# Attention steps spread over the input and output projections of a hybrid decoder mixer

**Profile.** One profiled execution on the slowest core, in us unless ns is written; L12 is line 12 of the kernel. 1 busy time (PEld: TensorE's weight loads), 2 busy tenths in 40 slices (PEclk: granted clock), 3 DMA queues, 4 the chain that ended last, 5 costly groups with the idle time before them and its releaser, 6 DMA issues.

```text
span 1489.4 us, 19263 instructions
## 1 busy us (share of the span) xinstructions
PE 1468.1 (99%) x6898; PEld 1220.0 (82%) x6898; DVE 1144.0 (77%) x940; ACT 946.4 (64%) x832; POOL 56.1 (4%) x79
## 2 busy tenths in 40 slices
PE   7999999999999999999999999999999999999998
PEld 5888888888888878888888888888888888888886
DVE  4565455555566688888888889888888888888887
ACT  5435443443534477777777777777777777777774
POOL 2002000000010000000000000000000000000000
PEclk9969999999996999999999999999999999999999
DMA  9726565555530379999999999999999999999994
GB/s 357 218 84 174 187 199 182 196 190 177 176 123 29 127 278 377 375 372 390 381 318 389 378 360 397 366 342 387 380 371 363 392 376 323 392 370 352 411 399 160
DMA packets 194875, 440.06 MB, mean 295 GB/s; under 512 B 7208, under 2 KB 9504, under 8 KB 194704
## 3 DMA queue, kind: packets, MB, share of 16 engines
q1 hardware_dynamic: 191088, 426.40, 78.5%
q0 software_dynamic: 3744, 13.08, 3.7%
HBM read 433.16 MB, written 6.29 MB: 295 GB/s over the span
## 4 chain that ended last, share of the span: by engine, by line
PE 94%; DMA 3%; DVE 2%; ACT 1%; issue 0%; SPq 0%; DVEq 0%
PE bank L387 28%; PE bank L389 28%; PE bank L388 28%; DMA raw<-in_w_in 3%; PE bank L1550 2%; PE bank L1435 1%; DVE wlo L354 1%; PE bank L1503 1%; PE bank L1378 1%; PE bank L1446 1%; PE bank L1669 0%; PE bank L1668 0%; ACT whi L349 0%; PE bank L1341 0%; PE bank L1312 0%
## 5 line engine op out<-in xcount | busy, mean ns | idle before, releaser
L354 DVE TENSOR_TENSOR wlo<-raw,whi 128x2048 fp32r<-128x2048 f32 (+1 forms) x404 | 922.1, 2286 | 217.9 <-ACT whi L349 217.6
L349 ACT ACTIVATE whi<-raw 128x2048 fp32r<-128x2048 f32 (+1 forms) x404 | 773.2, 1915 | 397.9 <-PE bank L389 386.2
L387 PE MATMUL bank<-whi,xTh 128*128 128x512 f32 (+1 forms) x1360 | 534.6, 393 | 6.6 <-issue 4.0
L389 PE MATMUL bank<-whi,xTl 128*128 128x512 f32 (+1 forms) x1360 | 527.3, 388 | 0.0
L388 PE MATMUL bank<-wlo,xTh 128*128 128x512 f32 (+1 forms) x1360 | 526.4, 387 | 0.0
L387 PEld LDWEIGHTS bank<-whi,xTh 128*128 128x128 f32 x1360 | 255.9, 188 | 60.0 <-issue 4.7
L389 PEld LDWEIGHTS bank<-whi,xTl 128*128 128x128 f32 x1360 | 255.7, 188 | 53.6
L388 PEld LDWEIGHTS bank<-wlo,xTh 128*128 128x128 f32 x1360 | 256.1, 188 | 49.9
L387 PE MATMUL bank<-whi,gTh 128*128 128x512 f32 x544 | 212.6, 391 | 0.0
L389 PE MATMUL bank<-whi,gTl 128*128 128x512 f32 x544 | 211.8, 389 | 0.0
L388 PE MATMUL bank<-wlo,gTh 128*128 128x512 f32 x544 | 211.7, 389 | 0.0
(11 more groups left out here) (225 smaller groups left out, 628.5 us busy)
## 6 DMA issues: line engine op xcount, KB each, us to landing
raw<-in_expert_w SPq DMA_DIRECT2D x336, 1024.0 KB, 6.8
raw<-in_ffn_w SPq DMA_DIRECT2D x42, 1024.0 KB, 5.0
raw<-in_w_in SPq DMA_DIRECT2D x16, 1024.0 KB, 5.6
raw<-in_w_out SPq DMA_DIRECT2D x8, 1024.0 KB, 8.7
big<-in_cmp_w POOLq DMA_DIRECT2D x4, 1024.0 KB, 8.9
ct<-in_consts SPq DMA_DIRECT2D x1, 1373.0 KB, 14.9
raw<-in_w_in SPq DMA_DIRECT2D x2, 560.0 KB, 17.6
x<-in_x SPq DMA_DIRECT2D x1, 1024.0 KB, 5.1
```

What stands on the lines that cost most here:

```text
L349: nc.scalar.activation(u.hi[:, 0:n], u.raw[:, 0:n], ACT.Copy).then_inc(s_hi, 1)
L354: nc.vector.tensor_tensor(u.lo[:, 0:n], u.raw[:, 0:n], u.hi[:, 0:n].bitcast(F32), ALU.subtract).then_inc(s_lo, 1)
L387: nc.tensor.matmul(o, xh, wh, start=start, stop=False)
L389: return nc.tensor.matmul(o, xl, wh, start=False, stop=stop)
```

**Timings so far.**

| | us |
|---|---|
| time, median of 3 runs (1477.87 to 1485.78) | 1478.57 |
| the profiled execution, its own time | 1491.32 |
| its span in the profile | 1489.4 |
| TensorE products busy | 1468.1 (99%) |
| VectorE busy | 1144.0 (77%) |
| ScalarE busy | 946.4 (64%) |
| mean granted TensorE clock | 0.979 |

**Reference program.**

```python
proj = hn @ w_in                      # 1024 x 2188, hn = rms_norm(x)
(q, kc, vc, ks, vs, kw, vw, gt, u, v, pin, bg, cg, hin) = jnp.split(proj, offs, axis=-1)
ya = nsa_mixer(...)                   # compressed, selected and window attention, 4 heads of 64
yb = sgu_mixer(u, v, ...)             # u * (tril(w_s) @ rms_norm(v) + b)
yc = pool_mixer(pin, ...)             # (windowed mean - pin) @ w * scale
yd = shortconv_mixer(bg, cg, hin, w)  # bg * conv3(cg * hin)
y = rms_norm([ya | yb | yc | yd])     # 256 columns each, normalised each by itself
x = x + y @ w_out                     # 1024 x 1024
x = x + ffn(rms_norm(x))
```

**Patch.** The three-pass products, the small products and the attention stay as they are; their order and their buffers change.

- The block of 140 columns is the seventh unit of the input projection and no longer the ninth.
- After input unit 6 come the pooling bands and the compression products, after unit 7 the transposes of queries and keys, inside unit 8 the gating product.
- The output projection is cut into parts of one or two of its chunks of 128 rows, and these stand between the steps of attention. The order of its units is changed (`OUT`).
- `keep_warm` is no longer called in the mixer.
- Gating and pooling results are normalised and transposed first, then convolution, then attention; before, the first three went together.
- VectorE takes the operand rests (`split_lo`) of the first four chunks ahead of the score maxima of step 1 (`scores(1)`), and the rests of two more behind them.
- The first unit of the feed-forward weights is rounded and its rest taken within the attention, and the operand behind the mixer has a list of its own on ScalarE (`operand_after_mixer`).
- `qT`, `dlt` and two of the convolution's inputs lie in the buffers `gTh` and `gTl`, free at that time; PSUM banks are given out anew.

```diff
-OUT_HALF = (1, 0, 0, 1)
+OUT = ((0, 1), (1, 1), (0, 0), (1, 0))
+PROB_BANKS = ((4,), (4, 7), (4,), (4, 5))
+SCORE_BANKS = ((0,), (6, 7), (5,), (6, 7))
+ATTN_OUT = ((6, 0), (6, 256), (5, 0), (6, 0))
+IN_UNITS = ((0, 0), (0, 1), (1, 0), (1, 1), (2, 0), (2, 1), (4, 0), (3, 0), (3, 1))
+IN_BLOCKS = (0, 1, 2, 4, 3)
+IN_USED = (2, 4, 6, 7, 9)
...
-        zk = [xn[:, :, 0:GW], xn[:, :, GW:2 * GW], xn[:, :, 3 * GW:4 * GW]]
+        zs = nc.alloc_sbuf_tensor_at("zs", [P, 2, NT, GW], F32, offset=gTl_at)
+        zk = [zs[:, 0], zs[:, 1], pr[:, :, CG:CG + GW]]
...
-        qT = pr[0:HD, :, CG:CG + 2 * GW].rearrange("p t (i s) -> p t i s", i=2)
-        dlt = pr[HD:P, :, CG:CG + 2 * GW].rearrange("p t (i s) -> p t i s", i=2)
+        gq = nc.alloc_sbuf_tensor_at("gq", [P, 2, 2, S], F32, offset=gTh_at)
+        qT, dlt = gq[0:HD], gq[HD:P]
...
```

TensorE's new function for a part of the output projection, and its new order from the end of the input projection on:

```diff
+                def out_part(n, chunks, first=False, last=False, ends=False):
+
+                    u, (b, h) = Unit(WOUT[L] + n), OUT[n]
+                    pe.wait_ge(s_lo, u.n + 1)
+                    wh = u.hi[:, :].rearrange("p (c n) -> p c n", c=4)
+                    wl = u.lo[:, :].rearrange("p (c n) -> p c n", c=4)
+                    for c in chunks:
+                        pe.wait_ge(xTl_ready, turned(k, c))
+                        j = c - 4 * h
+                        for t in range(NT):
+                            mm = three_passes(bank[2 * b + t][:, :], xTh[:, c, t * P:(t + 1) * P], xTl[:, c, t * P:(t + 1) * P],
+                                              wh[:, j, :], wl[:, j, :], first and c == chunks[0], last and c == chunks[-1])
+                    if ends:
+                        mm.then_inc(used, 1)
...
+                pe.wait_ge(qkT_ready, 3 * (L + 1))
+                pe.wait_ge(pr_ready, 10 * (L + 1))
+                scores(0)
...
+                turn_y(k, Y_ORDER[0:4], 6 * L + 2)
+                scores(1)
...
+                pe.wait_ge(mix_done, 6 * L + 6)
+                pe.wait_ge(a_max, 4 * L + 1)
+                out_part(0, (4, 5), first=True)
...
+                turn_probs(0)
+                pe.wait_ge(xTl_ready, turned(k, Y_ORDER[3]))
+                turn_y(k, Y_ORDER[4:6], 6 * L + 4)
+                out_part(2, (2, 3))
+                pe.wait_ge(a_max, 4 * L + 2)
+                attend(0)
+                out_part(0, (6, 7), ends=True)
...
+                out_part(1, (4, 5), first=True)
...
+                turn_probs(1)
+                pe.wait_ge(co_done, 2 * L + 2)
+                scores(2)
+                pe.wait_ge(a_done, 4 * L + 1)
+                attend(1)
+                out_part(1, (6, 7), ends=True)
+                pe.wait_ge(a_done, 4 * L + 2)
+                scores(3)
+                turn_probs(2)
+                attend(2)
+                out_part(3, (2,))
+                pe.wait_ge(a_done, 4 * L + 3)
+                turn_probs(3)
+                out_part(3, (3,))
+                attend(3)
+                turn_y(k, Y_ORDER[6:8], 6 * L + 6)
+                out_part(2, (0, 1), last=True, ends=True)
+                out_part(3, (0,))
+                turn_x(3 * L + 2, 0)
+                out_part(3, (1,), last=True, ends=True)
...
-                attend(0, lambda: scores(2))
-                attend(1, lambda: scores(3))
-                pe.wait_ge(zero_ready, 1)
-                pe.wait_ge(mix_done, 6 * (L + 1))
-                attend(2, lambda: keep_warm(3, 1))
-                keep_warm(4, 1)
-                attend(3, turn_others)
```

VectorE's new order in the same stretch (with parts left out):

```diff
+                scores(0)
...
+                normalise(1, 3, 6 * L + 1)
...
+                split_lo(k, k, Y_ORDER[0:4])
                 dve.wait_ge(kcT_psum, L + 1)
                 V.tensor_copy(kcT[:], bank[4][0:HD, 256:256 + CP]).then_inc(kcT_ready, 1)
+                rest_unit(dve, wout[2])
+                normalise(3, 4, 6 * L + 3)
+                scores(1)
+                split_lo(k, k, Y_ORDER[4:6])
...
                 attend(0)
+                rest_unit(dve, wout[3])
+                scores(2)
+                attend(1)
+                scores(3)
                 attend(2)
+                rest_unit(dve, Unit((DENSE, MOE)[L]))
                 attend(3)
```

More of the change, by code:

```diff
@@ L363, in xT_bank @@
         def xT_bank(k, c):
-            return bank[(3, 0, 1, 2)[c // 2] if is_y(k) else 2 + c // 2][:, (c % 2) * S:(c % 2 + 1) * S]
+            first = ((2, 3, 4, 5), (7, 3, 2, 2), (4, 5, 6, 7))[k % 3][c // 2]
+            return bank[first][:, (c % 2) * S:(c % 2 + 1) * S]
         def turned(k, c):
@@ L591, in next_operand, with operand_after_mixer @@
                 for i in range(ahead, SPL):
-                    if k == ROUTER and i == SPL - 1:
-                        square_x(n, k, 1)
-                        take(k, range(4, 8))
                     round_unit(act, Unit(base + i))
+                take(k, range(4, 8))
+                square_x(n, k, 1)
+            def operand_after_mixer(n, k, base):
                 if k != ROUTER:
+                    act.wait_ge(used, base)
+                take(k, range(0, 4))
+                round_unit(act, Unit(base + 1))
+                square_x(n, k, 0)
+                if k != ROUTER:
+                    round_unit(act, Unit(base + 2))
                     take(k, range(4, 8))
                     square_x(n, k, 1)
+                    return
+                square_x(n, k, 1)
+                take(k, range(4, 8))
+                round_unit(act, Unit(base + 2))
             def mixer(L):
@@ L612, in mixer, with evacuate @@
                 act.wait_ge(x_rstd, 2 * L + 1)
[L613 to L618, removed]
+                wout = [Unit(WOUT[L] + n) for n in range(W_OUT_UNITS)]
+                def evacuate(i):
+                    c = IN_BLOCKS[i]
+                    act.wait_ge(used, WIN[L] + IN_USED[i])
@@ L619, in mixer @@
                     n = min(FB, D_IN - c * FB)
                     for t in range(NT):
-                        nc.scalar.activation(pr[:, t, c * FB:c * FB + n], bank[2 * (c % 2) + t][:, 0:n], ACT.Copy,
+                        nc.scalar.activation(pr[:, t, c * FB:c * FB + n], bank[2 * (i % 2) + t][:, 0:n], ACT.Copy,
                                              scale=rsx[:, t:t + 1]).then_inc(pr_ready, 1)
[L623 to L639, removed]
+                def round_in(n):
+                    round_unit(act, units[n], in_words(n))
+                squares = [0]
+                def square_y(t, m):
+                    nc.scalar.activation(junk[:, :], xn[:, t, m * GW:(m + 1) * GW], ACT.Square,
+                                         accum_out=ssy[:, t, m:m + 1]).then_inc(y_sq, 1)
+                    squares[0] += 1
+                    act.wait_ge(y_sq, 8 * L + squares[0])
@@ new lines, in mixer @@
+                round_in(3)
+                evacuate(0)
+                round_in(4)
+                round_in(5)
+                evacuate(1)
+                act.wait_ge(pr_ready, 10 * L + 4)
+                nc.scalar.activation(gates[:].rearrange("p t h b -> p t (h b)"), pr[:, :, GT:GT + 12], ACT.Exp,
+                                     scale=-1.0).then_inc(gate_e, 1)
+                round_in(6)
+                round_in(7)
+                evacuate(2)
+                act.wait_ge(pr_ready, 10 * L + 6)
@@ new lines, in mixer @@
+                for t in range(NT):
+                    nc.scalar.activation(junk_v, pr[:, t, V0:V0 + GW], ACT.Square,
+                                         accum_out=ss[:, t, 6:7]).then_inc(v_ss, 1)
+                    act.wait_ge(v_ss, 2 * L + t + 1)
+                round_in(8)
+                evacuate(3)
+                for j in range(2):
+                    act.wait_ge(dlt_psum, 2 * L + j + 1)
+                    nc.scalar.copy(dlt[:, j], bank[6 + j][0:HD, :].rearrange("p (g s) -> p g s", g=2)).then_inc(dlt_ready, 1)
@@ L643, in mixer @@
                                    bank[[6, 7, 5][j]][0:HD, :].rearrange("p (h s) -> p h s", h=2)).then_inc(qkT_ready, 1)
-                for j in range(2):
-                    act.wait_ge(dlt_psum, 2 * L + j + 1)
-                    nc.scalar.copy(dlt[:, j], bank[j][0:HD, :].rearrange("p (g s) -> p g s", g=2)).then_inc(dlt_ready, 1)
+                act.wait_ge(gelu_in, L + 1)
+                nc.scalar.activation(hz[:], hy[:], ACT.Exp, scale=-2.0 * GELU_C).then_inc(gelu_e, 1)
+                round_unit(act, wout[1])
+                act.wait_ge(mix_done, 6 * L + 4)
+                for t in range(NT):
+                    square_y(t, 1)
+                evacuate(4)
+                round_unit(act, wout[2])
                 def probs(i):
@@ L679, in copy_probs @@
                             act.wait_ge(a_o, k)
-                        nc.scalar.copy(pT[:, kt], bank[4 + kt][:, :].rearrange("p (h q) -> p h q", h=NH)).then_inc(a_Tr, 1)
+                        nc.scalar.copy(pT[:, kt], bank[PROB_BANKS[i][kt]][:, :].rearrange("p (h q) -> p h q", h=NH)).then_inc(a_Tr, 1)
                 k = 3 * L + 1
```

(101 more changed lines are left out.)

289 lines of the change are left out of this document (117 added, 172 removed).

**Estimate beforehand.** TensorE was taken to bound the kernel where the change acts, much of it at half clock; 25.6 us of clock and about 3 us of fillers, less 13 us of waits, gave about 16 us: 1462 us, range 1448 to 1480.

**Effect.** Slower: a run takes 1.0% more time than it did.

| | before | after |
|---|---|---|
| time, median | 1480.2 us (4 runs) | 1500.51 us (4 runs, 1499.68 to 1502.01) |
| ratio after to before, 95% interval | | 1.0102, 1.0054 to 1.015 |
| span of the profiled execution | 1489.4 us | 1498.6 us |
| its mean granted clock | 0.979 | 0.987 |
| TensorE products busy | 1468.1 us | 1459.4 us |

The change makes the kernel slower. The two medians give a ratio of 1.014, inside the interval. In 25 later runs of the kernel before the median is 1479.2 us. By the medians the loss is about 21 us; the interval allows 8 to 22 us.

The account below looks back on a forecast made before the run.

Parts of the forecast that it names:

- The sum of the clock: 80 to 120 us (layer 0), 450 to 480 us (layer 1): clock staying at 2.4 GHz gives back 25.6 us.
- The step on new waits: In each layer, new waits and some microseconds still at half clock take 5 to 8 us, 13 us in all.
- The fillers: Seven products of zeros per layer, under 0.3 us each at full clock; dropping them gives about 3 us.
- The strongest way to the other side: VectorE and ScalarE order: TensorE waits 6 us more per layer, clock falls, near 1488 us; slower by over 0.5%: chance 0.10.

**Why the prediction was wrong.**

The forecast was 1462 us (1448 to 1480), measured were 1500.5 us.

**The main cause.** The kernel became slower mainly through a wait that the change lays bare behind the last attention product. The change spends 72 of the 96 output products of a layer between the attention steps, and the 24 that are left behind the last step all need its result. There TensorE waits 2.9 us for the scaled attention result and 1.6 us for its split operand, in each layer, and the clock falls to 1.2 GHz in the wait. With only this wait taken away (chunks 0 and 1 read another mixer's finished result, all work kept) the kernel took 1483.2 us: 17.3 of the 21 us that the change cost by the medians. Of these, 14.4 us lie behind the first output product, where the edit acts: some 10 us of idle time and 4 us of clock. The rest comes mostly from the convolution's products ahead of it, where the clock stayed up without a cause that was found. With the wait filled by products of zeros instead, the clock from 130 to 140 us rose from 0.66 to 1.00 and the kernel took 1493.8 us. The Trainium skill, TensorE: Matmul & The Clock Gate, section "HAM oscillation — how this bites in real kernels", tells of a kernel in which waits throttle TensorE again and again; these two runs agree in kind, as the clock fell in the wait and stayed up where the wait was filled.

**The sum of the clock was read from an execution that is not the usual one.** This is the step by which the forecast of a gain failed. The forecast took 25.6 us from stretches of the one profiled execution (40 us at 0.66, 30 us at 0.60), and took it off the median. In 25 further runs of the kernel before, 19 took 1477.5 to 1481.2 us at a mean clock of 0.987 to 0.990, and 6 took 1490.4 to 1494.3 us at 0.979 or 0.980. The profile (1489.4 us, 0.979) is of the second kind: by span times (1 - clock), an estimate, the clock cost it 31 us (1489.4 x 0.021). The usual execution pays 15 us (1477 x 0.010), in the whole kernel. The change pays 19.5 us (1498.6 x 0.013). So the clock that came back in the profile, 31 - 19.5, is not there against the usual execution, in which the change pays 4.7 us more. (The estimate makes 16 us between the two kinds, and 12 were measured, so it is good to a few us.) The kernel without the wait for the attention result shows the same: it paid 10.4 us for the clock, only 4 to 5 less than the usual execution of before, had 9 us more of idle time than the profiled one, and at 1483.2 us was still 4 us slower than the kernel before. The figures of before had the sign of it: the profiled execution took 1491.32 us and the median was 1478.57. The Trainium skill, TensorE: Matmul & The Clock Gate, section "What's actually happening", states that the number of slow products differs between runs of one kernel, as the monitor runs by a phase of its own; that the two kinds here come from this was not tested.

**The step on new waits was mis-sized and misplaced.** The forecast put 13 us for both layers on waits and remaining half clock. It expected them in VectorE's queue and at the step from the last input block to the convolution and the first output part, and gave the chain behind the last attention product no time. The waits alone are 19.8 us, against 1.9 us before; at the step to the convolution and the first output part 0.4 us are recorded in layer 0 and 0.8 us in layer 1. They lie behind the last attention product (4.5 us in each layer), at the operand of the feed-forward part (2.6 and 1.1 us in layer 0, as the last output product reads a chunk that ScalarE is to overwrite), ahead of the router (1.8 us, before 1.1) and between the last attention steps (2 us in each layer). New waits of 17.9 us and 4.7 us more of clock make 22.6 us; about 21 were measured. What the operand wait costs by itself is read from the trace and was not tested.

**The fillers.** The forecast counted 3 us for the 14 products of zeros that the change drops. No run tested this term by itself.

**The strongest way to the other side was near in kind, not in size.** It had 6 us more of waits in each layer, the clock falling in them as before, and 1488 us. The waits were 10.7 us in layer 0 and 9.1 us in layer 1, and a usual execution of before had less half clock to lose than the profiled one.

**What was right.** In the stretches that had 0.66 and 0.60 in the profiled execution the clock was 0.91 and 0.89. With the 72 dense products moved back behind the attention, the mean clock of the kernel fell from 0.987 to 0.969, but waits came with it, so that the two are not taken apart. And the products do cover: with all 72 moved back the changed kernel took 1522.5 us, with 24 of them moved back 1510.8 us. That is also why moving them back is no cure. The changed attention is a longer chain than that of before: in layer 0 it took 35 us from the scores of its second step to its last product, with the 72 products in it or without them, against 24 us before. The same products can't cover both it and the last result. A part of its length is that scores are no longer issued a step ahead, since the output sums hold banks 0 to 3: with all output products behind the attention, putting this look-ahead back took the changed kernel from 1522.5 to 1508.6 us. Taken away from the kernel before by itself it made 1488.6 us, 9 us more by the medians, with an interval that just allows no change (1.0032, 0.9998 to 1.0065). How the remaining length is shared out between the other changed lists stays open.

**What to carry to other kernels.**

Dense work that is used to fill gaps is a fixed store: before it is moved forward, look at what it covers where it stands, above all behind the last step, whose result must pass through several engines before it can be used. Check the operand that the last product reads, too, if the next stage overwrites it. And before a sum is built on the granted clock of a profiled execution, set that execution's time beside the median of the timed runs; where they differ by as much as the gain that is hoped for, the sum is of another execution.

**What the runs showed of the hardware.**

The kernel before has two kinds of executions: a clock of 0.987 to 0.990 with about 1479 us, and 0.979 or 0.980 with about 1491 us. None of the 25 runs with a known clock lies between 1481.2 and 1490.4 us, though one of the four earlier runs, for which no clock is recorded, took 1485.8 us. Only the second kind has a trace, so that where the first kind keeps its clock isn't known. TensorE was at half clock for much of the time in the second kind while it issued small float32 products without a recorded gap (40.00 us busy from 80 to 120 us at 0.66), so being busy did not by itself hold the clock up.

A wait of 4.5 us behind the last attention product of each layer cost about 7 us: its own length and 2 to 2.6 us in products at 1.2 GHz behind it (5.2 us in both layers came back when the wait was filled; with the wait taken away 14.4 us came back, 10.5 of them idle time).
